# Cross attention with rescaled exponentials and heads made as channels, in a one-core Trainium2 kernel

**Trace summary.** How to read it: one execution, slowest core, us unless ns; L and a number is a source line. 1 busy time by engine, 2 the same in 40 slices (tenths; PEclk the granted TensorE clock), 3 DMA queues, 4 the chain that set the end, 5 groups by cost and what they waited for, 6 DMA issues and landing times.

```text
span 1161.5 us, 22481 instructions
## 1 busy us (share of the span) xinstructions
PE 1119.2 (96%) x9837; PEld 1065.4 (92%) x9837; DVE 733.0 (63%) x1036; ACT 568.7 (49%) x761; POOL 73.4 (6%) x134
## 2 busy tenths in 40 slices
PE   8999999999999999999799999999998899999998
PEld 8788889789999999988688999999987889999997
DVE  5557657455665556677888856555586865655553
ACT  6355646344544344675345544444475664443343
POOL 2410011100000000400000000000011000000000
PEclk9999999999999999999899999999999999999999
DMA  7943444325555555534000545455554225555541
GB/s 260 309 145 111 154 173 179 145 84 181 182 193 191 187 182 182 207 114 144 1 3 3 185 174 193 188 182 182 182 211 149 76 76 180 184 186 189 191 190 42
DMA packets 29862, 182.70 MB, mean 157 GB/s; under 512 B 3591, under 2 KB 6872, under 8 KB 8900
## 3 DMA queue, kind: packets, MB, share of 16 engines
q1 hardware_dynamic: 24608, 174.07, 41.3%
q0 software_dynamic: 1888, 4.75, 1.5%
q10 hardware_dynamic: 3268, 2.43, 0.7%
HBM read 180.18 MB, written 1.07 MB: 156 GB/s over the span
## 4 chain that ended last, share of the span: by engine, by line
PE 81%; DVE 8%; ACT 5%; issue 3%; POOL 2%; DMA 1%; ACTq 0%; DVEq 0%; POOLq 0%
PE bank L683 78%; DVE w_lo L1500 2%; ACT w_hi L2321 2%; DMA w_raw<-in_weights 1%; PE bank L697 1%; ACT exps L2420 1%; PE bank L878 1%; DVE inverse L2211 1%; PE bank L687 0%; DVE inverse_t L2236 0%; PE bank L1222 0%; POOL inverse_rms_diagonals L2848 0%; ACTq L2495 0%; ACT squares_n L2587 0%; DVE x_channels_lo L1595 0%
## 5 line engine op out<-in xcount | busy, mean ns | idle before, releaser
L1500 DVE TENSOR_TENSOR w_lo<-w_raw,w_hi 128x2048 fp32r<-128x2048 f32 x159 | 362.6, 2291 | 200.2 <-ACT w_hi L2321 199.8
L2321 ACT ACTIVATE w_hi<-w_raw 128x2048 fp32r<-128x2048 f32 x163 | 310.2, 1914 | 110.0 <-DMA w_raw<-in_weights 104.7
L683 PE MATMUL bank<-x_channels_hi,w_hi 128*128 128x256 f32 x1424 | 230.6, 285 | 3.2 <-DVE proj L1570 1.4
L683 PE MATMUL bank<-x_channels_lo,w_hi 128*128 128x256 f32 x1424 | 227.2, 283 | 0.0
L683 PE MATMUL bank<-x_channels_hi,w_lo 128*128 128x256 f32 x1424 | 220.5, 278 | 0.0
L683 PEld LDWEIGHTS bank<-x_channels_hi,w_hi 128*128 128x128 f32 x1424 | 196.0, 192 | 6.9 <-issue 3.4
L683 PEld LDWEIGHTS bank<-x_channels_lo,w_hi 128*128 128x128 f32 x1424 | 193.3, 190 | 0.0
L683 PEld LDWEIGHTS bank<-x_channels_hi,w_lo 128*128 128x128 f32 x1424 | 191.4, 189 | 0.0
L683 PE MATMUL bank<-hidden_hi,w_lo 128*128 128x256 f32 x528 | 103.3, 284 | 0.0
L683 PE MATMUL bank<-hidden_hi,w_hi 128*128 128x256 f32 x528 | 102.1, 280 | 0.0
L683 PE MATMUL bank<-hidden_lo,w_hi 128*128 128x256 f32 x528 | 101.7, 280 | 0.0
(11 more groups left out here) (448 smaller groups left out, 1547.4 us busy)
## 6 DMA issues: line engine op xcount, KB each, us to landing
w_raw<-in_weights SPq DMA_DIRECT2D x163, 1024.0 KB, 4.8
mem_rows<-in_mem POOLq DMA_DIRECT2D x2, 1024.0 KB, 6.0
xn<-in_x SPq DMA_DIRECT2D x1, 1024.0 KB, 5.3
w_raw<-in_weights SPq DMA_DIRECT2D x2, 512.0 KB, 8.5
bias<-bias_rows ACTq DMA_DIRECT2D x2, 512.0 KB, 9.2
bias<-bias_rows ACTq DMA_DIRECT2D x1, 1024.0 KB, 11.1
out<-xn SPq DMA_DIRECT2D x4, 256.0 KB, 3.1
wide_masks<-in_triangle_masks POOLq DMA_DIRECT2D x1, 832.0 KB, 8.1
```

The lines of the kernel that those rows point to most:

```text
L683: return nc.tensor.matmul(out, lhs, rhs, start=start, stop=stop)
L1500: V.tensor_tensor(k.w_lo[:, s, :], k.w_raw[:, s, :], k.w_hi[:, s, :].bitcast(F32), ALU.subtract).then_inc(k.lo_done, 1)
L2321: A.activation(k.w_hi[:, s, :], k.w_raw[:, s, :], ACT.Copy).then_inc(k.hi_done, 1)
```

**Starting point.**

- Median of 3 runs: 1160.52 us (1157.23, 1160.52, 1161.66)
- Time of the profiled execution: 1162.8 us
- Its span in the profile: 1161.5 us
- PE busy: 1119.2 us, 96%
- DVE busy: 733.0 us, 63%
- ACT busy: 568.7 us, 49%
- Mean granted clock of TensorE: 0.99
- Cross attention, first logits to first matmul of `co0`: 214.31 to 253.32 us

**Reference program.**

```python
def memory_cross_attention(x, mem, norm_g, mem_g, wq, wk, wv, wo):
    h = rms_norm(x, norm_g)
    m = rms_norm(mem, mem_g)
    q = (h @ wq).reshape(B_, S, MEM_HEADS, MEM_HEAD_DIM)
    k = (m @ wk).reshape(B_, M, MEM_HEADS, MEM_HEAD_DIM)
    v = (m @ wv).reshape(B_, M, MEM_HEADS, MEM_HEAD_DIM)
    logits = jnp.einsum('bshd,bmhd->bhsm', q, k, ...) * (MEM_HEAD_DIM ** -0.5)
    p = jax.nn.softmax(logits, axis=-1)
    o = jnp.einsum('bhsm,bmhd->bshd', p.astype(v.dtype), v, ...)
    return o.reshape(B_, S, MEM_HEADS * MEM_HEAD_DIM) @ wo
```

**Change tried.** It is confined to cross attention on PE, DVE and ACT, which gets code of its own in place of the shared `attention`:

- **Exponentials scaled in rows.** After the reciprocal of the row sums, DVE multiplies the exponentials in place (two instructions of 128 x 256, SBUF to SBUF). PE's transposes wait for this (`exps_normed`) instead of for the exponentials.
- **Values as the stationary operand.** The product with the values has `cross_v` loaded and `weights_t` moving: four fp32 matmuls of 256 columns for each head, as before, but the head comes out as channels.
- **Split from the banks.** ACT copies the bank to `oc_channels_hi` (one 128 x 512 for each head) and DVE subtracts for `oc_channels_lo`. Gone are the division from PSUM to `xn`, the 16 transposes of `xn` and the two passes that split them.
- **Memory keys turned sooner.** They stand ahead of the last head's values, and wait no more for `oc_channels`.
- `oc_channels` has other places in SBUF, since it is now written while `cross_qT` and the memory tiles are in use.

The core of the diff:

```diff
@@ PE
-    attention("c", lambda i: unit() if i else None)
-    PE.wait_ge(*k.exped.all("c"))
-    PE.wait_ge(*k.pt.all("c"))
-    turns("oc", (0, 1, 2, 3), k.o.all("c"))
+    def cross_logits(h):
+        if h >= 2:
+            PE.wait_ge(*k.exped.at("c", h - 2))
+        for tok in range(NT):
+            for kk in range(2):
+                lhs, rhs = k.logit_operands("c", h, tok, kk)
+                m = matmul(bank[4 + h % 2][:, tok * S:(tok + 1) * S], lhs, rhs, kk == 0, kk == 1)
+        m.then_inc(k.qk.sem, 1)
+    def cross_exps_turned(h):
+        PE.wait_ge(*k.weighed.at("c", h))
+        if h >= 2:
+            PE.wait_ge(*k.pt.at("c", h - 2))
+        e = k.exps("c", h)
+        for c in range(0, NT * S, P):
+            m = nc.tensor.transpose(bank[6 + h % 2][:, c:c + P], e[:, c:c + P], ident)
+        m.then_inc(k.e_turned.sem, 1)
+    def cross_values(h):
+        PE.wait_ge(*k.pt.at("c", h))
+        if h >= 2:
+            PE.wait_ge(*k.cross_lo.at("c", h - 2))
+        pt = k.ptbuf[:, (h % 2) * 512:(h % 2) * 512 + NT * S].rearrange("p (t j c) -> p t j c", t=NT, j=2)
+        for b in range(2):
+            for j in range(2):
+                m = matmul(bank[2 + h % 2][:, b * S:(b + 1) * S].rearrange("p (t c) -> p t c", t=NT),
+                           k.cross_v[:, j, 256 * h + P * b:256 * h + P * (b + 1)], pt[:, :, j, :], j == 0, j == 1)
+        m.then_inc(k.pv.sem, 1)
+    for i in range(5):
+        if i < 4:
+            cross_logits(i)
+        if i:
+            cross_exps_turned(i - 1)
+        if i >= 2:
+            cross_values(i - 2)
+        if 1 <= i < 4:
+            unit()
     kept("kv_m0")
     kept("kv_m1")
+    PE.wait_ge(*k.exped.all("c"))
     for n in range(2):
-        PE.wait_ge(*k.ch_hi.at("oc", n))
-        PE.wait_ge(*k.ch_lo.at("oc", n))
         heads_turned(f"mk{n}", [(k.mk_rows[n][:, tok, b * P:(b + 1) * P], P) for b in range(2) for tok in range(NT)], (4 + n,))
-    PE.wait_ge(*k.o.all("c"))
-    channel_job("co0", k.OC["oc"], "oc")
+    cross_values(3)
+    PE.wait_ge(*k.cross_lo.at("c", 1))
+    channel_product("co0", 0, k.OC["oc"])
+    PE.wait_ge(*k.cross_lo.at("c", 3))
+    channel_product("co0", 1, k.OC["oc"])
     channel_job("co1", k.OC["oc"])
@@ DVE
...
-    attention("c", lambda i: unit())
-    channels_lo("oc", (0, 1, 2, 3))
+    def cross_maxima(h):
...
+    def cross_exps_normed(h):
+        stat, E = k.stats[:, h, :], k.exps("c", h)
+        V.wait_ge(*k.exped.at("c", h))
+        V.reciprocal(stat[:, 4:6], stat[:, 2:4]).then_inc(k.inverse.sem, 1)
+        V.wait_ge(*k.inverse.at("c", h))
+        for tok in range(NT):
+            cols = slice(tok * S, (tok + 1) * S)
+            r = V.tensor_scalar(E[:, cols], E[:, cols], stat[:, 4 + tok:5 + tok], None, ALU.mult)
+            if tok == 0:
+                k.dve.mark(r)
+        r.then_inc(k.weighed.sem, 1)
+    def cross_heads_lo(h):
+        high, low = k.OC["oc"]
+        V.wait_ge(*k.cross_hi.at("c", h))
+        V.tensor_tensor(low[:, 2 * h:2 * h + 2, :], bank[2 + h % 2][:, :].rearrange("p (k t) -> p k t", k=2),
+                        high[:, 2 * h:2 * h + 2, :].bitcast(F32), ALU.subtract).then_inc(k.cross_lo.sem, 1)
+    for i in range(7):
+        if i < 4:
+            cross_maxima(i)
+        if 1 <= i < 5:
+            cross_exps_normed(i - 1)
+        if i >= 3:
+            cross_heads_lo(i - 3)
+        if i < 5:
+            unit()
@@ ACT
...
+    def cross_exps_kept(h):
+        A.wait_ge(*k.e_turned.at("c", h))
+        if h >= 2:
+            A.wait_ge(*k.pv.at("c", h - 2))
+        at = (h % 2) * 512
+        A.activation(k.ptbuf[:, at:at + NT * S], bank[6 + h % 2][:, :], ACT.Copy).then_inc(k.pt.sem, 1)
+    def cross_heads_hi(h):
+        A.wait_ge(*k.pv.at("c", h))
+        A.activation(k.OC["oc"][0][:, 2 * h:2 * h + 2, :], bank[2 + h % 2][:, :].rearrange("p (k t) -> p k t", k=2),
+                     ACT.Copy).then_inc(k.cross_hi.sem, 1)
+    for i in range(5):
+        if i < 4:
+            cross_exps(i)
+        if i:
+            cross_exps_kept(i - 1)
+        if i >= 3:
+            cross_heads_hi(i - 3)
+        unit()
     for n in range(2):
         heads_copied(f"mk{n}", 0, k.mem_kT[n][:, :, :])
+    cross_heads_hi(2)
+    cross_heads_hi(3)
```

More of the change, by code:

```diff
@@ L423, in memory @@
         self.OC = {n: (work(f"{n}_channels_hi", kb, [P, KT, S], F32R), work(f"{n}_channels_lo", kb + 8, [P, KT, S], F32R))
-                   for n, kb in (("mixed", 64), ("oc", 8), ("bmix", 33))}
+                   for n, kb in (("mixed", 64), ("bmix", 33))}
+        self.OC["oc"] = (work("oc_channels_hi", 40, [P, KT, S], F32R), work("oc_channels_lo", 72, [P, KT, S], F32R))
         self.OC["amix"] = (work("amix_channels_hi", 36, [P, KT, S], F32R), work("amix_channels_lo", 60, [P, KT, S], F32R))
@@ L850, in attention @@
         for i in range(n + 2 + after):
-            if i < n and tag in ("c", "l"):
-                if i >= 2:
-                    PE.wait_ge(*(k.maxed if bias else k.exped).at(tag, i - 2))
-                for tok in range(NT):
-                    for kk in range(2 if tag == "c" else 1):
-                        lhs, rhs = k.logit_operands(tag, i, tok, kk)
-                        m = matmul(bank[4 + i % 2][:, off[tok]:off[tok] + spans[tok]], lhs, rhs, kk == 0, tag != "c" or kk == 1)
-                m.then_inc(k.qk.sem, 1)
-            elif i < n and (step == 2 or i % 2 == 0):
+            if i < n and (step == 2 or i % 2 == 0):
                 h0 = i * step
@@ L1703, in maxima @@
                 V.wait_ge(*k.dve.so_far())
[L1704 to L1709 removed]
+                V.tensor_scalar(stat(h)[:, 0:2], stat(h)[:, 0:2], scale, None, ALU.mult).then_inc(k.maxed.sem, 1)
         for i in range(n + 2 + (finish is not None)):
@@ L1847, in vector_program @@
     unit = one_unit(["kv_m0", "kv_m1"], memory_values)
-    attention("c", lambda i: unit())
-    channels_lo("oc", (0, 1, 2, 3))
+    def cross_maxima(h):
+        stat = k.stats[:, h, :]
+        V.wait_ge(*k.qk.at("c", h))
+        for tok in range(NT):
+            k.dve.mark(V.tensor_reduce(out=stat[:, tok:tok + 1], in_=bank[4 + h % 2][:, tok * S:(tok + 1) * S], axis=AX.X, op=ALU.max,
+                                       negate=True))
+        V.wait_ge(*k.dve.so_far())
+        V.wait_ge(*k.rstd_done.all("cross"))
+        V.tensor_tensor(stat[:, 0:2], stat[:, 0:2], k.rstd_cols("cross"), ALU.mult).then_inc(k.maxed.sem, 1)
+    def cross_exps_normed(h):
[3 more added lines that the diff above has]
+        V.wait_ge(*k.inverse.at("c", h))
+        for tok in range(NT):
+            cols = slice(tok * S, (tok + 1) * S)
[17 more added lines that the diff above has]
+            unit()
     residual_job("co0", 0)
@@ L2560, in scalar_program, with cross_exps @@
     unit = one_unit(["kv_m0", "kv_m1"], memory_keys)
-    attention("c", lambda i: unit())
-    channels_hi("oc", (0, 1, 2, 3))
+    def cross_exps(h):
+        E, stat = k.exps("c", h), k.stats[:, h, :]
+        A.wait_ge(*k.maxed.at("c", h))
+        if h >= 2:
+            A.wait_ge(*k.e_turned.at("c", h - 2))
+        for tok in range(NT):
+            cols = slice(tok * S, (tok + 1) * S)
+            e = A.activation(E[:, cols], bank[4 + h % 2][:, cols], ACT.Exp, bias=stat[:, tok:tok + 1],
+                             scale=k.rstd_cols("cross")[:, tok:tok + 1], accum_out=stat[:, 2 + tok:3 + tok])
+            if tok == 0:
+                k.act.mark(e)
+        e.then_inc(k.exped.sem, 1)
+    def cross_exps_kept(h):
+        A.wait_ge(*k.e_turned.at("c", h))
+        if h >= 2:
+            A.wait_ge(*k.pv.at("c", h - 2))
[13 more added lines that the diff above has]
+        unit()
     for n in range(2):
         heads_copied(f"mk{n}", 0, k.mem_kT[n][:, :, :])
+    cross_heads_hi(2)
+    cross_heads_hi(3)
     residual_job("co0", 0)
```

16 lines of the change are left out of this document (6 added, 10 removed).

**Estimate beforehand.** The prediction took PE as the bound, busy 1119.2 of 1161.5 us. Waits 5.73 + 2 x 1.93 + 1.97, less 1.66 and 3.26, give +6.64; two clock falls add 3.4: +10.0, 1170.5 us, range 1166.0 to 1174.8.

**Outcome.** The kernel now needs 0.74% more time.

| | before | after |
|---|---|---|
| Median of 4 runs each | 1159.62 us (1157.23 to 1161.66) | 1168.31 us (1167.72 to 1168.40) |
| Ratio | 1 | 1.0074, 95% interval 1.0057 to 1.0090 |
| Span of the profiled execution | 1161.5 us | 1166.9 us |
| Cross attention, first logits to `co0` | 39.01 us | 48.19 us |

A forecast was written before the change was run, and what follows sets the result against it.

The forecast's parts named there:

- two falls: Cross attention: clock falls behind the first wait and one shorter wait, +3.4 us, +10.0 in all; chance 0.42.
- first fall alone: Rival in cross attention: only the 6.4 us wait lowers the clock, +8.3 us in all, 1168.9 us; chance 0.18.
- 7 to 13 us later than 253.3: Sign named for a right forecast: how much later `co0` starts than in the kernel before.
- The first head pays for DVE's queue: Head 0's transposes wait for DVE's `w_lo`, maxima of head 1, reciprocal and rescaling: start 224.21 instead of 218.48, +5.73 us.
- 1.93 us twice, 1.97 once: New PE waits for rescaling before the second, third and fourth transposes of exponentials: 1.93, 1.93 and 1.97 us.
- Wait for `mem_v`: PE's wait before the unit at 230.11 goes, since that unit comes later and `mem_v` is done first: -1.66 us.
- Saved: 3.26, if the split is hidden: Last head's transposes to `co0`: 16 transposes of `xn` and three waits go if the last head's split is hidden.
- The clock: TensorE in cross attention: two falls of its granted clock at 1.7 us each, +3.4 us.
- Each of the three waits of about 1.9 us has a chance of 3 in 7: Shorter waits before later transposes: 1.3 clock falls expected, one likeliest, counted from seven earlier places where PE stood.
- The Trainium skill's rule of the prediction: Only gaps beyond a certain length halve the clock: the first wait would, the three shorter ones would not.
- Nothing gives it back: After `co0` has begun, PE runs without waits for weights, so the stage's delay is carried to the end.
- The other side: Rival: rescaling reaches DVE ahead of `w_lo` and maxima, so head 0 pays only 0.87; -2.4 us, 1158.1 us; chance 0.06.

The follow-up runs named there:

- e1: Changed kernel with one `w_lo` on DVE moved from ahead of the maxima of head 1 to behind the rescaling of head 0; 1161.52 us, ratio to before 1.0026.
- e2: Changed kernel with every rescaling moved ahead on DVE, before the next head's maxima and the piece that stood before it; 1154.75 us, ratio to before 0.9966.
- e6: Changed kernel with the rescaling ahead of the next head's maxima on DVE for heads 1 and 2 alone; 1165.14 us, ratio to before 1.0042.
- e7: e2 with the memory keys turned behind the last head's values again; 1155.72 us, ratio to before 0.9976.
- e4: Kernel before with the rescaling alone, heads going to `xn` by a plain copy; 1171.56 us, ratio to before 1.0108.
- e5: Changed kernel with 52 unused transposes of the identity put into PE's first wait; 1165.04 us, ratio to before 1.0045.
- e9: Changed kernel with 27 unused transposes of the identity in PE's first wait, 3.3 us of it left; 1170.64 us, ratio to before 1.0090.
- e10: Changed kernel with 20 unused transposes of the identity in PE's first wait, 4.1 us of it left; 1167.20 us, ratio to before 1.0079.
- e11: Changed kernel with 29 unused transposes of the identity in PE's first wait, 3.1 us of it left; 1169.14 us, ratio to before 1.0089.
- e8: e2 with the logits of heads 0 and 1 moved ahead of the unit of `kv_m0` on PE; 1152.38 us, ratio to before 0.9952.

**Why the prediction was right, and where not.**

**Direction and size: right.** Forecast +10.0 us (1170.5), measured +8.7 (1168.31), within the range; of the 2.2 us between the two times 0.9 are the median of before, 1159.62 with a fourth run instead of 1160.52. The likeliest case was two falls; what happened in the stage is the rival "first fall alone" (+8.3), with a fall that lasted twice as long as it had there. Of the signs that were named, `co0` "7 to 13 us later than 253.3" came out at 6.8 (260.10), since the whole stage began 2.40 sooner in this profile; in the stage's own time it is 9.2.

**"The first head pays for DVE's queue": right, to 0.02 us.** It had been read from the rows of the kernel before: the start of the reciprocal there (223.34), with the order of the new program laid on it. e1 shows the cause by moving one instruction.

**"1.93 us twice, 1.97 once": right.** The three parts of it (0.20, 0.86, 0.87) came from three rows each, and the price taken for the rescaling, 0.87, is 0.86. e2 and e6 show that the order on DVE makes these waits.

**Wait for `mem_v`: -1.85 instead of -1.66.** The values' product was taken at 1.73 us, like the logits, since it has as many matmuls and columns. But a unit begins 1.54 us behind it (234.71 to 236.25 in the trace after, and 237.96 to 239.50 in that of before). The wait that I worked out from 1.73 was too short by 0.19. The same step makes the saving behind the last head -3.41 instead of -3.26: the last values to `co0` are 258.56 to 260.10, 1.54 us. A start-to-start distance depends on what comes next: 1.73 where transposes follow (values 255.96 to 257.69 as well as logits), 1.54 where matmuls of weights follow. I had read it only where transposes follow.

**"Saved: 3.26, if the split is hidden": right.** Nothing waits before `co0`. e7 shows that the moved keys are part of the cover, with 0.6 us.

**The clock: the mis-sized term.** "Each of the three waits of about 1.9 us has a chance of 3 in 7" failed. The stage of the changed kernel and of seven of its variants holds 23 waits of 1.8 to 2.0 us (3 in after, 4 in e1, 3 each in e4, e5, e9, e10 and e11, 1 in e6), and none was followed by a fall. The count took each place of the earlier trace rows as one that lowers the clock or doesn't. The other profiles show that the same place does both. The wait of 1.67 us at 99.24 stands in all 13 profiles, with the same instructions on PE around it, and the clock fell behind it in 8 of them and not in the other 5 (e1, e7, e9, e10, e11). In the profile of after, the place that had a fall in the earlier trace rows at 885.73 has none, and the one at 919.34, which had none, has one. First e9 at the first of these places, then after at the other two:

```profile
98.71:104.71 6.00, 4.33 (x37) 4.03 (x38) 4.61 (x17) 3.98 (x14) 0.12 (x1) 1.00 0.00 0
892.28:899.78 7.50, 5.05 (x23) 4.08 (x24) 4.59 (x9) 4.71 (x11) 0.50 (x2) 1.00 0.40 142
924.33:930.33 6.00, 3.72 (x20) 3.61 (x20) 4.38 (x23) 4.14 (x16) 0.00 (x0) 0.76 0.00 0
```

So whether the clock falls at such a place differs from one execution to the next, and this may also be all that separates e9 from e11. But it is not one chance for all short waits, since none in 23 in this stage and 8 in 13 behind the shorter wait at 99.24 don't go together. What sets it is not shown. The other half of the term erred the other way: the fall behind the first wait was taken at 1.7 us and cost 2.69, since it lasted 6.8 us and not the 3.4 that the falls of the earlier trace rows last. That the two errors nearly cancel, 2.69 instead of 3.4, is luck.

The Trainium skill's rule of the prediction ("TensorE: Matmul & The Clock Gate", "HAM oscillation — how this bites in real kernels"), by which only gaps beyond a certain length lower the clock, agrees with the 23 short waits and with the full one, and for this stage it gave the number of falls better than my count did. The falls of the earlier trace rows it doesn't explain, nor the 8 in 13 behind 1.67 us, and by e9 and e11 (3.3 us without a fall, 3.1 us with one) no single length can separate all waits.

**"Nothing gives it back": right.** The 9.2 us of the ledger appear in the medians as 8.7.

**The other side.** Its price for "rescaling costs only itself" was -2.4 us. With the order that it supposes (e2) the result is -3.8 us: the 0.87 and the 3.26 were near (0.85 and 3.46), but the wait for `mem_v` went as well, since the later unit passes it. The rival's mechanism was sound; its condition, DVE's order, wasn't met by this change.

**What to carry to other kernels.**

A new wait on an in-order engine costs what stands ahead of the awaited instruction in that engine's queue, not what the instruction takes: here 0.86 us of work made PE wait 6.4, 1.9, 1.9 and 2.0 us, where it had waited 0.7 us and then not at all. Read from the trace of before when the neighbour in the queue ends, lay the new order on it, and put the instruction that the busiest engine waits for ahead of weight splitting and of the next head's maxima. Then look whether other work can be moved into the first wait that is left, as e8 does with a unit.
